# Value products between the two pairs of turned groups, in twelve steps of the first mixer

### Which function is being tuned?

```python
def dilated_branch_prompt(q, k, v, window, dil):
    ...
    s = jnp.einsum('brnqhd,brnkhd->brnhqk', qr, kk)
    ...
    s = jnp.where(valid[None, None, :, None], s, NEG)
    m = jnp.max(s, axis=-1, keepdims=True)
    e = jnp.exp(s - m)
    den = jnp.sum(e, axis=-1, keepdims=True)
    o = jnp.einsum('brnhqk,brnkhd->brnhqd', e, vv) / den
    lse = (m + jnp.log(den))[..., 0]
    ...
def dilated_attn_prompt(q, k, v):
    ...
    res = [dilated_branch_prompt(qf, kf, vf, w, d) for w, d in DIL_PAIRS]
    return combine_branches([r[0] for r in res], [r[1] for r in res])
```

### What does the change do?

In the first mixer, where the turned unit has four groups and the step's scores are a single piece of columns (none left for the place between the groups), the value products of unit `step - 4` are issued between the first two and the last two groups instead of at the step's end. The condition holds in twelve steps: 8 to 10, 16 to 18, 24 to 26 and 32 to 34.

```diff
                     turn_p(u, groups[:first])
                     scores(step, pieces[early:])
+                    between = groups[first:] and not unit_at(u)[1] and not pieces[early:] and step >= VALUE_LAG
+                    if between:
+                        values(step - VALUE_LAG)
                     if groups[first:]:
                         turn_p(u, groups[first:])
                 else:
+                    between = False
                     scores(step, pieces[early:])
...
-                if 0 <= step - VALUE_LAG < UNITS:
+                if 0 <= step - VALUE_LAG < UNITS and not between:
                     values(step - VALUE_LAG)
```

### What did one profiled run look like?

How to read it: one execution, slowest core, us unless ns; L and a number is a source line. 1 busy time by engine, 2 the same in 40 slices (tenths; PEclk the granted TensorE clock), 3 DMA queues, 4 the chain that set the end, 5 groups by cost and what they waited for, 6 DMA issues and landing times.

```text
span 2559.3 us, 39454 instructions
## 1 busy us (share of the span) xinstructions
PE 2466.2 (96%) x16305; PEld 2288.8 (89%) x16305; DVE 1060.0 (41%) x2210; ACT 675.8 (26%) x1186; POOL 196.9 (8%) x239
## 2 busy tenths in 40 slices
PE   7999998888889999999999999999999999999998
PEld 6778866655569999999999999999999999999998
DVE  4312056555784533333233333457233333333325
ACT  5221133355664321111111111164201111111112
POOL 0020100044432000000000000040000000000000
PEclk9999999999998999999999999998999999999999
DMA  4321289944562011110111111111111111111101
GB/s 164 111 82 71 113 310 407 367 160 140 181 197 86 9 58 50 50 50 34 34 50 34 50 50 50 35 47 34 50 50 35 49 50 50 50 50 50 34 25 70
DMA packets 119687, 229.42 MB, mean 90 GB/s; under 512 B 6259, under 2 KB 82372, under 8 KB 116971
## 3 DMA queue, kind: packets, MB, share of 16 engines
q1 hardware_dynamic: 113731, 179.60, 20.6%
q0 software_dynamic: 5808, 47.64, 5.4%
HBM read 209.32 MB, written 51.41 MB: 102 GB/s over the span
## 4 chain that ended last, share of the span: by engine, by line
PE 86%; issue 4%; DVE 3%; DMA 3%; SPq 2%; ACT 1%; POOL 1%; DVEq 0%; ACTq 0%
PE ps L1830 74%; PE ps L1864 2%; DMA kraw<-cache_win_k_a 2%; PE ps L793 2%; PE ps L812 2%; PE ps L777 2%; SPq L901 1%; PE ps L1919 1%; DMA wraw<-w_out 1%; PE ps L2147 1%; ACT sm L681 1%; PE ps L1958 1%; POOL sm L1062 1%; DVE pT L576 0%; SPq L904 0%
## 5 line engine op out<-in xcount | busy, mean ns | idle before, releaser
L1830 PE MATMUL ps<-xn,ws 128*128 128x384 f32 (+1 forms) x6744 | 1117.7, 326 | 0.0
L1830 PEld LDWEIGHTS ps<-xn,ws 128*128 128x128 f32 x6744 | 1112.1, 188 | 0.8
L1830 PE MATMUL ps<-hh,ws 128*128 128x384 f32 (+1 forms) x3168 | 530.4, 327 | 0.0
L1830 PEld LDWEIGHTS ps<-hh,ws 128*128 128x128 f32 x3168 | 524.8, 188 | 0.0
L1651 DVE TENSOR_TENSOR act_h<-act_s,ps 128x384 f32<-128x384 f32 x132 | 70.4, 533 | 847.1 <-ACT act_s L1260 847.1
L1260 ACT ACTIVATE act_s<-ps 128x384 f32<-128x384 f32 x132 | 62.7, 475 | 1204.9 <-PE ps L1830 1096.2
L1630 DVE TENSOR_TENSOR x<-ps,x 128x384 f32<-128x384 f32 (+1 forms) x552 | 284.8, 533 | 186.8 <-PE ps L1830 185.1
L1830 PE MATMUL ps<-wp,xn 128*128 128x512 f32 (+1 forms) x1080 | 245.4, 389 | 0.0
L1830 PEld LDWEIGHTS ps<-wp,xn 128*128 128x128 f32 (+1 forms) x1080 | 196.3, 182 | 48.9
L622 DVE TENSOR_TENSOR ws<-wraw,ws 128x2048 fp32r<-128x2048 f32 x63 | 143.9, 2284 | 5.3 <-ACT ws L617 5.3
L1062 POOL TENSOR_TENSOR sm<-sm,pstat 128x128 f32<-128x128 f32 (+7 forms) x96 | 108.8, 1147 | 322.8 <-DVE pstat L554 322.8
(11 more groups left out here) (213 smaller groups left out, 1797.9 us busy)
## 6 DMA issues: line engine op xcount, KB each, us to landing
wraw<-w_gate SPq DMA_DIRECT2D x22, 1024.0 KB, 5.4
wraw<-w_up SPq DMA_DIRECT2D x22, 1024.0 KB, 5.3
wraw<-w_down SPq DMA_DIRECT2D x22, 1024.0 KB, 5.0
kraw<-cache_win_k_a SPq DMA_DIRECT2D x8, 2048.0 KB, 14.6
vraw<-cache_win_v_a SPq DMA_DIRECT2D x8, 2048.0 KB, 11.5
kraw<-cache_k_b SPq DMA_DIRECT2D x64, 256.0 KB, 5.8
vraw<-cache_v_b SPq DMA_DIRECT2D x64, 256.0 KB, 11.2
o_wk_s<-cache_win_k_a POOLq DMA_DIRECT2D x8, 2032.0 KB, 9.4
```

Of the source, the lines that this page charges most:

```text
L1830: r = mm(out, w(a), m(b_), start=(i == 0 and q_ == 0), stop=(i == n - 1 and q_ == 2))
```

### What were the times without the change?

| what | before |
|---|---|
| median of 3 runs | 2561.03 us |
| lowest to highest | 2557.34 to 2562.01 us |
| the profiled execution, its time | 2561.25 us |
| its span | 2559.3 us |
| TensorE busy | 2466.2 us (96%) |
| VectorE busy | 1060.0 us (41%) |
| ScalarE busy | 675.8 us (26%) |
| GpSimd busy | 196.9 us (8%) |
| mean granted TensorE clock | 0.992 of 2.4 GHz |

### What did the forecast say?

TensorE was taken to set the first mixer's pace except where it waits for VectorE, with VectorE and ScalarE setting it at the second mixer's start. 2.4 - 0.8 = 1.6 us faster gave 2559.4 us, range 2555.5 to 2562.5.

### Did it help?

About level: a run takes 0.19% less time than it did.

| | before | after |
|---|---|---|
| median of 13 runs each | 2559.58 us | 2555.00 us |
| lowest to highest | 2556.62 to 2562.01 us | 2550.38 to 2557.68 us |
| span of the profiled execution | 2559.3 us | 2554.3 us |
| TensorE busy | 2466.2 us | 2465.1 us |

The ratio is 0.9981, with a 95% interval of 0.9973 to 0.9988: 4.9 us faster by the ratio, 4.6 by the medians. The median of before, over more runs, stands 1.45 us under that of the first three.

What follows compares the result with a forecast made beforehand.

Steps and rivals of the forecast that it cites:

- The stop as what can be gained, and the covering: First mixer, twelve changed steps: TensorE stops 0.51 us each, 6.1 us in all; value products (1.53 us) cover the stop.
- The first failed step: First three pairs: after part is lost again, 0.8 us gained per pair, 2.4 us in all, passed on.
- Two losses: Pair's first step: output subtraction (0.69 us) delays the next step's copy; third step: one-block copy comes after delayed masking.
- The second failed step: Last three changed steps, at the second mixer's start: VectorE's mask moves back about 0.8 us, so 0.8 us is charged.
- the forecast's other figure: All twelve changed steps: the whole stop gained with nothing given back would make the time 2554.9 us.
- The way to slower: Next scores wait for delayed masking; four pairs lose 0.8 us each, 2564.2 us; slower by over 0.2% had chance 0.04.

### Why the gain was three times the forecast

**The main cause of the measured outcome.** TensorE stood still for 0.51 us in each of twelve steps, until VectorE had copied the group two before out of the PSUM bank. Value products of 1.3 to 1.75 us whose inputs were long ready now run in that time. The stops fell from 6.1 us in twelve to 1.0 us in three, and the kernel from 2559.58 to 2555.00 us. With the products moved as early, but ahead of all four groups, where they cover no stop, the stops stayed at 5.8 us and the time at 2560.92 us, against 2559.71 before (ratio 1.0006, 0.9997 to 1.0015): it is the place between the groups that gains, not the earlier products. The wait guards a bank that is used again. The Trainium skill, on the page "PSUM — Partial Sum Buffer", section "PSUM bank collisions raise a hardware error", asks for PSUM to be guarded by semaphores, by bank in the simple version; the waits here do that. No run here shows a collision, or what a third bank in place of two would give.

**The stop as what can be gained, and the covering: right, but for the bound.** The forecast took 6.1 us of stops for the most that there is, and the products as long enough to fill one. They are: from the first turned groups to what follows them TensorE takes 1.02 us now, where 1.60 us passed before, 0.58 us less. But 0.51 us per stop is not quite the most. A whole first step gained 0.67 us and a third one 0.54, and with the output subtraction put one step later, so that no stop was left, a clean pair was 1.77 us shorter, where its three stops add up to 1.53.

**The first failed step: "0.8 us gained per pair of the first three".** Each pair of score rows has its three changed steps at its start. With the products moved in the nine steps of the first three pairs alone, the kernel was 4.1 us faster by the ratio (0.9984, 0.9975 to 0.9993), and a clean pair took 12.15 us for its three steps where it had taken 13.53, with the rest of the pair unchanged: 1.38 us per pair, 4.1 us in three, where 2.4 us was forecast. Two losses had been charged. One exists, but doesn't take the whole gain of a step: in the middle step VectorE does the output subtraction (0.69 us) ahead of the copy, a stop of 0.34 us stays, and the step gains 0.17 us and not some 0.5. With the subtraction a step later that stop was gone, and the middle step took 3.92 us in place of 4.31. The other charge was that after the third step a copy of one block comes behind the delayed masking. It costs nothing: TensorE waits 0.43 us for that copy, as it did before, because the mask ends (583.56 us) just before TensorE's own group is ready to be copied (583.61 us).

**The second failed step: "here I charge 0.8 us".** At the start of the second mixer, steps 32 to 35, the forecast moved the masks back by 0.8 us and all behind them. Counted from the first scores of step 32, the mask of step 35 came 0.30 us later (15.47 against 15.17 us). The forecast charged the delay of one step and took off nothing for what TensorE had gained in the two steps ahead: the products of the third step are 1.68 us start to start, less 0.58 for the stop that they cover, less 0.84 (0.67 and 0.17) for the steps ahead, which leaves about 0.3. (Its 0.7 to 1.0 us for the delay of a single step was also small for this one: 1.68 less 0.58 is 1.1.) And VectorE, with its masks, did not yet set the pace there, as the forecast had it. Before, the last mask of step 35 ended at 16.49 us (667.24 + 0.69 - 651.44) and the next scores began at 17.18, held by TensorE's own products; after, they follow a mask by 0.06 us. So 0.63 us was free, 0.30 used, and 0.33 us is gained: the scores come after 16.84 us. With the products moved in these three steps alone the trace gives 16.84 us again, and the time (ratio 1.0001, 0.9992 to 1.0011) can't tell so small a gain from none. The rest of the 1.39 us that TensorE had gained went into a new wait of 0.97 us. With the products ahead of all groups the same count holds in the trace: mask 1.69 us later, 0.63 free, scores 1.05 later.

**The sum.** 3 x 1.38 + 0.34 = 4.48 us, as measured (4.6 by the medians, 3.1 to 6.9 by the interval). The interval is too wide to confirm the terms one by one; they rest on the traces. The forecast time missed by 4.4 us: 2.9 in these two terms, 1.45 in the median of before, which was drawn from three runs. With the median of 13 runs the forecast gain of 1.6 us would have given 2558.0 us, still 3.0 too slow. That the forecast's other figure, 2554.9 us for the whole stop gained, lies next to the measured time is luck: it stands for a gain of 6.1 us, counted from a start 1.45 us too high.

**The way to slower** asked for a loss of 0.8 us in each pair by scores waiting for masks. In the first three pairs no such loss showed: the step behind the three took 4.39 us in both kernels, and the rest of the pair was equal too. Such a delay is real where the products delay the masks without covering a stop: put ahead of all groups, they made it 18.23 us from the scores of step 32 to those of step 36, in place of 17.18.

**What the profiles of single executions don't carry.** The changed kernel's profile is 5.0 us shorter, near the measured gain, but by accident. At the mixer's start it was already 1.9 us ahead (500.60 against 502.49 us at the first transposes), where nothing of the change has run yet; in the six profiles of this case that moment lies anywhere from 499.96 to 504.06 us. And in the mixer it lost about 1.5 us more than the other to a lowered clock: 1.9 + 4.5 - 1.5 is 4.9. The count within clean stretches is what agrees with the times of many runs.

### What carries over to other kernels?

Where an in-order engine stops for a buffer, independent work that stands before or behind the stop can be moved into it; look for a ping-pong of buffers where the engine waits for the copy two groups back. When a delay is followed through other engines, count it from a common anchor, and take off both the time that the delayed engine has already gained and the slack between the delayed result and its reader, before any loss is charged. A gain of 0.05% per site is better read between two anchors of a trace than from the total.

### What did the runs show of the hardware?

TensorE's granted clock falls to its lower level (1.2 of 2.4 GHz) for some microseconds at the starts of some pairs, and not of others with the same instructions. Busy us by engine in stretches of 2 us, then PEclk (the granted clock, 1.00 is full), DMA share and GB/s; kernel before, behind the waits of 1.78 us that end at 533.36 and 573.14 us (steps 8 and 16):

```profile
535.00:537.00 2.00, 1.62 (x10) 1.28 (x12) 1.16 (x10) 1.06 (x3) 0.35 (x1) 0.52 0.04 8
...
575.00:577.00 2.00, 1.84 (x24) 1.48 (x24) 1.01 (x10) 1.32 (x5) 0.82 (x1) 1.00 0.00 0
```

The changed kernel, after such waits at 569.68 and 646.88 us:

```profile
572.00:574.00 2.00, 2.00 (x19) 1.67 (x16) 0.00 (x0) 0.20 (x1) 0.00 (x0) 0.50 0.00 0
```

```profile
649.00:651.00 2.00, 2.00 (x22) 1.33 (x19) 0.96 (x9) 0.62 (x3) 0.39 (x1) 1.00 0.03 8
```

TensorE had been idle for 1.78 us ahead of each of the four, and the stretches of 2 to 2.6 us that reach up to and over these waits are at 1.00. A fall costs 1.1 to 1.6 us, by the ten at such crossings in the six profiles: the first step takes 5.29 us (533.36 to 538.65) in place of 3.94, and 4.84 (569.68 to 574.52) in place of 3.27. It struck two of four such crossings in the profile before, three in the changed kernel's, one in that with nine steps moved, one in that with three, one in that with the products ahead of all groups, and two in that with the later subtraction. For the rise of the clock at a kernel's start, the Trainium skill says that it comes after 6, 11 or 14 matmuls in one and the same kernel, from run to run ("TensorE: Matmul & The Clock Gate", Part 1, "What's actually happening"). No pair of traces here shows one kernel twice; what they show is that falls, too, hit or spare equal instruction sequences. Whether the denser stream of the change alters how often the clock falls isn't settled by these few profiles; the measured gain agrees with the sum without it.
